# A transformer layer on eight cores: own-row results turned by half transposes, one first load, wide and own work in runs of four chunks

**Trace summary.** How to read it: one execution, slowest core, us unless ns; L and a number is a source line. 1 busy time by engine, 2 the same in 40 slices (tenths; PEclk the granted TensorE clock), 3 DMA queues, 4 the chain that set the end, 5 groups by cost and what they waited for, 6 DMA issues and landing times.

```text
span 631.0 us, 6357 instructions; the slowest of 8 cores (622.5 to 631.0 us)
## 1 busy us (share of the span) xinstructions
PE 563.1 (89%) x2530; PEld 299.2 (47%) x2530; DVE 172.3 (27%) x267; ACT 188.1 (30%) x312; POOL 56.8 (9%) x71
## 2 busy tenths in 40 slices
PE   2999999999999999999999999999996776777675
PEld 1776666766666666565743433343431221222121
DVE  2695466485524862134111000000000000000000
ACT  3845684756417662234120100101100000000000
POOL 3030030302301320012002000000000000000000
PEclk9999999999999999999868888888899999999999
DMA  8999999998687899999899999999999999999995
GB/s 242 312 339 339 332 311 333 329 326 263 205 269 246 269 319 316 341 321 333 279 316 335 327 349 342 344 325 324 341 342 339 333 336 334 340 338 338 341 334 196
DMA packets 29093, 198.71 MB, mean 315 GB/s; under 512 B 3288, under 2 KB 4184, under 8 KB 5768
## 3 DMA queue, kind: packets, MB, share of 16 engines
q1 hardware_dynamic: 27792, 195.38, 93.2%
q0 software_dynamic: 752, 2.27, 1.5%
q10 hardware_dynamic: 520, 0.66, 0.3%
HBM read 197.38 MB, written 0.92 MB: 314 GB/s over the span
## 4 chain that ended last, share of the span: by engine, by line
PE 67%; DMA 29%; SPq 1%; ACT 1%; DVE 1%; POOL 1%; issue 1%; DVEq 0%; ACTq 0%
PE acc L678 29%; DMA raw_R<-in_w_gate_up 16%; DMA raw_R<-in_w_down 11%; PE acc L666 10%; PE acc L668 9%; PE acc L667 9%; PE aux L691 3%; DMA raw_R<-in_w_in 2%; PE acc L691 2%; PE aux L702 1%; PE aux L745 1%; PE aux L762 1%; PE aux L770 1%; SPq L495 1%; PE aux L746 1%
## 5 line engine op out<-in xcount | busy, mean ns | idle before, releaser
L678 PE MATMUL acc<-raw_R,x2T 128*64 128x512 f32 x544 | 138.9, 658 | 20.1 <-DMA raw_R<-in_w_gate_up 20.1
L666 PE MATMUL acc<-w_hi,xT 128*128 128x512 f32 x256 | 107.1, 418 | 12.6 <-DVE xT L1188 12.6
L668 PE MATMUL acc<-w_hi,xT 128*128 128x512 f32 x256 | 102.0, 398 | 0.0
L667 PE MATMUL acc<-w_lo_R,xT 128*128 128x512 f32 x256 | 101.9, 398 | 0.0
L1507 DVE TENSOR_TENSOR w_lo_R<-raw_R,w_hi 128x1024 fp32r<-128x1024 f32 x63 | 80.2, 1285 | 77.9 <-ACT w_hi L1163 77.6
L678 PEld LDWEIGHTS acc<-raw_R,x2T 128*64 128x64 f32 x544 | 39.9, 148 | 107.7 <-issue 79.7
L1163 ACT ACTIVATE w_hi<-raw_R 128x1024 fp32r<-128x1024 f32 x63 | 64.5, 1049 | 13.0 <-DMA raw_R<-in_w_in 8.2
L666 PEld LDWEIGHTS acc<-w_hi,xT 128*128 128x128 f32 x256 | 49.2, 192 | 39.4 <-issue 26.7
L1478 DVE TENSOR_TENSOR hT<-gate,acc 128x256 f32<-128x256 f32 x11 | 4.6, 422 | 221.5 <-ACT gate L1137 221.5
L1132 ACT ACTIVATE accs<-acc,rs 128x512 f32<-128x512 f32 x22 | 15.1, 688 | 144.5 <-PE acc L678 144.5
L668 PEld LDWEIGHTS acc<-w_hi,xT 128*128 128x128 f32 x256 | 49.2, 192 | 11.3
(11 more groups left out here) (193 smaller groups left out, 415.6 us busy)
## 6 DMA issues: line engine op xcount, KB each, us to landing
raw_R<-in_w_gate_up SPq DMA_DIRECT2D x64, 1024.0 KB, 32.5
raw_R<-in_w_in SPq DMA_DIRECT2D x39, 1024.0 KB, 22.9
raw_R<-in_w_out SPq DMA_DIRECT2D x16, 1024.0 KB, 7.3
raw_X<-in_w_gate_up SPq DMA_DIRECT2D x16, 1024.0 KB, 32.3
raw_R<-in_w_down SPq DMA_DIRECT2D x15, 1024.0 KB, 33.6
raw_W<-in_w_gate_up SPq DMA_DIRECT2D x8, 1024.0 KB, 31.2
raw_R<-in_xk_w SPq DMA_DIRECT2D x4, 1024.0 KB, 6.3
raw_R<-in_xv_w SPq DMA_DIRECT2D x4, 1024.0 KB, 10.8
```

The costliest lines, as they stand in the source:

```text
L666: pe.matmul(to, x_h, hi[:, k, :], start=first, stop=False)
L667: pe.matmul(to, x_h, lo[:, k, :], start=False, stop=False)
L668: mm = pe.matmul(to, x_l, hi[:, k, :], start=False, stop=last)
L678: mm = pe.matmul(bank(g)[k * T:(k + 1) * T, :], stationary(g, tiles[n]), raw_of(c)[:, k, :], start=i == 0, stop=n >= len(tiles) - KT)
```

**Starting point.**

- median of 3 runs: 633.0 us (630.62 to 674.48)
- the profiled execution: 632.87 us
- its span on the slowest core (core 5): 631.0 us (all cores 622.5 to 631.0 us)
- PE busy: 563.1 us (89%)
- ACT, DVE, POOL busy: 188.1, 172.3, 56.8 us
- moved by DMA: 198.71 MB, mean 315 GB/s
- idle before own matmuls, for w_gate_up: 20.1 us in R slots, 5.5 us in X slots

**Task.**

```python
h = rmsnorm(x, attn_norm)
q, k, v, xr, yr = split(h @ w_in)                      # 2048 -> 5 x 1024
o_attn = diff_attention(rmsnorm(q), rmsnorm(k), v)     # 8 heads, bias, 64-token chunk-causal mask
o_rnn = rmsnorm(scan(gates(conv(xr))) * gelu(yr))      # causal conv of width 4, linear scan
x = x + concatenate([o_attn, o_rnn]) @ w_out
x = x + cross_attention(rmsnorm(x), mem, xq_w, xk_w, xv_w) @ xo_w   # 4 heads, 256 memory tokens
g, u = split(rmsnorm(x) @ w_gate_up)                   # 2048 -> 2 x 5632
x = x + (silu(g) * u) @ w_down
```

**Modification.** There are three parts. First, for the groups q, yr, or, oa, xq and xo the halves are added before the turn: ScalarE copies (and scales) only the lower 64 partitions to `accs`, VectorE adds the upper 64 from PSUM, and TensorE turns the sum by four transposes of 64 rows (`turn_half`); the feed-forward groups keep `turn`. This is 13 turns. Second, the first transfer brings the first weight tile and the first two tiles of x together, the second transfer the second weight tile, x follows in three loads instead of four, the column vectors go by ScalarE's queue, and the first chunk has its own order of conversion and matmul. Third, in the first stage wide and own groups alternate by four chunks. The diff, cut to its core:

```diff
-def by_pairs(a, b):
+def by_fours(a, b):
 
     a, b = chunks(a), chunks(b)
-    return [c for i in range(0, len(a), 2) for c in a[i:i + 2] + b[i:i + 2]]
-
-
-
-ORDER = chunks("xr0") + by_pairs("xr1", "q0") + by_pairs("k0", "yr0") + by_pairs("k1", "yr1") + by_pairs("v0", "q1")
+    return [c for i in range(0, len(a), 4) for c in a[i:i + 4] + b[i:i + 4]]
+
+
+
+ORDER = chunks("xr0") + by_fours("xr1", "q0") + by_fours("k0", "yr0") + by_fours("k1", "yr1") + by_fours("v0", "q1")
...
-PLACES = {**{f"R{n}": 64 + 8 * n for n in range(10)}, "R10": 196.875, "R11": 180.75, "R12": 188.75, "R13": 144, "R14": 204.875, "R15": 212.875,
+PLACES = {"R0": 120, "R7": 64, **{f"R{n}": 64 + 8 * n for n in (1, 2, 3, 4, 5, 6, 8, 9)}, "R10": 196.875, "R11": 180.75, "R12": 188.75, "R13": 144, "R14": 204.875, "R15": 212.875,
...
-X_LOADS = {0: (0, 2), 1: (2, 6), 2: (6, 10), 4: (10, 16)}
-X_LOAD_OF = [n for n, (a, b) in enumerate(X_LOADS.values()) for _ in range(a, b, KT)]
+X_LOADS = {0: (KT, 6), 2: (6, 10), 4: (10, KD)}
+X_LOAD_OF = [0] + [n + 1 for n, (a, b) in enumerate(X_LOADS.values()) for _ in range(a, b, KT)]
...
-        srcT = at(128, "srcT", [P, KD, S])
+        src = at(126, "src", [P, NB + KD * S])
+        head, srcT = src[:, 0:NB + KT * S], src[:, NB:NB + KD * S].rearrange("p (k t) -> p k t", t=S)
...
-            sp.dma_start(cols[:, :], A["cols"]).then_inc(cols_in, 16)
...
+                if c == 0:
+                    sp.dma_start(head, A["head"]).then_inc(x_in[0], 16)
+                    sp.dma_start(raw_tile(0, 1), A["head_2"]).then_inc(loaded[LOADED[0][0]], 16)
...
+            def first_wide():
+
+                for k in range(KT):
+                    hi, lo = w_hi[:, 0, k, :], lo_tile(0, k)
+                    to = [acc[b][:, :] for b, _ in BANKS["xr0"]]
+                    x_h, x_l = ([xT[:, k, o + b * P:o + (b + 1) * P] for b in range(TB)] for o in (0, LO))
+                    pe.wait_ge(hi_ready, k + 1)
+                    pe.wait_ge(x_hi, k + 1)
+                    for b in range(TB):
+                        pe.matmul(to[b], x_h[b], hi, start=k == 0, stop=False)
+                    pe.wait_ge(lo_ready, k + 1)
+                    for b in range(TB):
+                        pe.matmul(to[b], x_h[b], lo, start=False, stop=False)
+                    pe.wait_ge(x_lo, k + 1)
+                    for b in range(TB):
+                        mm = pe.matmul(to[b], x_l[b], hi, start=False, stop=False)
+                return mm
 
             def wide(g, i, c):
+                if c == 0:
+                    return first_wide()
...
+            def turn_half(to, n):
+
+                for f in range(4):
+                    mm = pe.transpose(to[:, f * T:(f + 1) * T], accs[0:T, n, f * P:(f + 1) * P], ident[0:T, 0:T])
...
-                    mm = turn(to, key[1] if kind == "d" else STAGE.index(g) % 2)
+                    if kind == "d":
+                        mm = turn(to, key[1])
+                    else:
+                        mm = turn_half(to, STAGE.index(g) % 2)
...
-                act.activation(accs[:, n % 2, :], bank(g)[:, :], ACT.Copy, scale=scale).then_inc(acc_free[BANKS[g][0][0]], 1)
+                act.activation(accs[0:T, n % 2, :], bank(g)[0:T, :], ACT.Copy, scale=scale).then_inc(half_ready, 1)
...
-                        to_accs(f"q{i}", dc(C_R2))
+                        to_accs(f"q{i}", dc(C_R2)[0:T])
...
+            act.dma_start(cols[:, :], A["cols"]).then_inc(cols_in, 16)
+            act.wait_ge(x_in[0], 16)
+            act.activation(w_hi[:, 0, 0], raw_tile(0, 0), ACT.Copy).then_inc(hi_ready, 1)
+            act.wait_ge(cols_in, 16)
+            split_input(0, pair(srcT, 0), x_hi, "attn_norm")
+            act.wait_ge(loaded[LOADED[0][0]], LOADED[0][1])
+            act.activation(w_hi[:, 0, 1], raw_tile(0, 1), ACT.Copy).then_inc(hi_ready, 1)
...
+            def add_half(g, scale):
+
+                n = STAGE.index(g)
+                dve.wait_ge(half_ready, n + 1)
+                b, at = BANKS[g][0][0], accs[0:T, n % 2, :]
+                if scale is None:
+                    dve.tensor_tensor(at, acc[b][T:2 * T, :], at, ALU.add).then_inc(acc_free[b], 1)
+                else:
+                    dve.scalar_tensor_tensor(out=at, in0=acc[b][T:2 * T, :], scalar=scale, in1=at, op0=ALU.mult, op1=ALU.add)\
+                       .then_inc(acc_free[b], 1)
+
+            def own_halves(c):
+                for i in range(2):
+                    if c == LAST[f"q{i}"] + LEAD:
+                        add_half(f"q{i}", dc(C_R2)[0:T])
...
+                for j in range(4):
+                    if c == LAST[f"or{j}"] + LEAD:
+                        add_half(f"or{j}", None)
+                    if c == LAST[f"oa{j}"] + LEAD:
+                        add_half(f"oa{j}", None)
+                    if c == X3_C[j] + 1:
+                        add_half(f"xo{j}", None)
+                if c == LAST["xq"] + LEAD:
+                    add_half("xq", factor("x2")[0:T])
...
+                own_halves(c)
...
+        maps |= {"head": np.ascontiguousarray(np.concatenate([first[:, 0, :], x[:, :KT].reshape(P, -1)], axis=1))}
+        maps |= {f"x{a}": np.ascontiguousarray(x[:, a:b].reshape(P, -1)) for a, b in X_LOADS.values()}
```

More of the change, by code:

```diff
@@ L107 @@
 END = len(ORDER)
-BY_TILE = (0, END - 1)
 AT = {c: n for n, c in enumerate(ORDER)}
@@ L369, in build @@
         aux_done, aux_free = ([sem(f"{n}{i}") for i in range(2)] for n in ("aux_done", "aux_free"))
-        joined = sem("joined")
-        cols_in, x_in, mem_in = sem("cols_in"), [sem(f"x_in{i}") for i in range(len(X_LOADS))], [sem(f"mem_in{i}") for i in range(2)]
+        joined, half_ready = sem("joined"), sem("half_ready")
+        cols_in, x_in, mem_in = sem("cols_in"), [sem(f"x_in{i}") for i in range(len(X_LOADS) + 1)], [sem(f"mem_in{i}") for i in range(2)]
         bias_src_in, small_in, gates_in = sem("bias_src_in"), sem("small_in"), sem("gates_in")
@@ L415, in factor, with half_of, raw_tile, lo_tile @@
             return rs[:, k:k + 1]
+        def half_of(c):
+            h = ORDER[c][1] % 2
+            return 1 - h if pair_of(c) == pair_of(0) else h
         def raw_of(c):
-            h = ORDER[c][1] % 2
+            h = half_of(c)
             return raw[SLOT[pair_of(c)]][:, KT * h:KT * (h + 1)]
         def lo_of(c):
-            h = ORDER[c][1] % 2
+            h = half_of(c)
             return w_lo[SLOT[pair_of(c)]][:, KT * h:KT * (h + 1)]
+        def raw_tile(c, k):
+            return src[:, 0:NB] if (c, k) == (0, 0) else raw_of(c)[:, KT - 1 - k if c == 0 else k]
+        def lo_tile(c, k):
+            return lo_of(c)[:, KT - 1 - k if c == 0 else k]
         def pair(src, j):
@@ L489, in _ @@
                 n = col0 // NB * (ROWS[weight] // (2 * KT * P)) + tiles[KT * i] // (2 * KT)
-                if pair_of(c) in HALVED:
+                if c == 0:
+                    sp.dma_start(head, A["head"]).then_inc(x_in[0], 16)
+                    sp.dma_start(raw_tile(0, 1), A["head_2"]).then_inc(loaded[LOADED[0][0]], 16)
+                elif pair_of(c) in HALVED:
                     h = i % 2 * KT * NB
@@ L497, in _ @@
                     a, b = X_LOADS[c]
-                    sp.dma_start(srcT[:, a:b, :], A["x"][:, a:b, :]).then_inc(x_in[X_LOAD_OF[a // KT]], 16)
+                    sp.dma_start(srcT[:, a:b, :].rearrange("p k t -> p (k t)"), A[f"x{a}"]).then_inc(x_in[X_LOAD_OF[a // KT]], 16)
             for j in range(2):
@@ L622, in stationary, with needs @@
                 return xo[:, t, :]
-            def needs(g, i):
+            def needs(g, i, c):
                 if i == 0:
@@ L647, in needs, with ready @@
                     pe.wait_ge(mul_done, i // 2 + 1)
[L649 to L655, removed]
+            def ready(g, i, c):
+                if g == "xr0":
+                    pe.wait_ge(x_lo, KT * (i + 1))
+                pe.wait_ge(lo_ready, KT * (WIDE_AT[c] + 1))
+            def first_wide():
[14 more added lines that the diff above has]
+                return mm
             def wide(g, i, c):
+                if c == 0:
+                    return first_wide()
+                ready(g, i, c)
                 hi, lo = w_hi[:, WIDE_AT[c] % RING], lo_of(c)
@@ L660, in wide @@
                     t = GROUPS[g][2][KT * i + k]
-                    ready(g, i, c, k)
                     first, last = i == 0 and k == 0, i == KC - 1 and k == KT - 1
@@ L839, in _ @@
             for c, (g, i) in enumerate(ORDER):
-                needs(g, i)
+                needs(g, i, c)
                 (wide if g in WIDE else own)(g, i, c).then_inc(w_used, 1)
@@ L1082, in steps @@
                     if c == LAST[f"yr{i}"] + LEAD:
-                        to_accs(f"yr{i}", dc(C_R2))
+                        to_accs(f"yr{i}", dc(C_R2)[0:T])
                     if c == LAST[f"v{i}"] + LEAD:
@@ L1120, in steps @@
                     act.wait_ge(rs_ready, FACTORS["x2"][2])
-                    to_accs("xq", factor("x2"))
```

(23 more changed lines are left out.)

**After the run.** Run time stayed within half a per cent, down by 0.32%.

The changed kernel takes 631.04 us (median of 20 runs) against 632.75 us for the kernel before in the same comparison; the ratio is 0.9968, 95% interval 0.9954 to 0.9983. That is 2.0 us faster, where 7 us were forecast. The ratio leaves out the executions in which the chip ran slower (two before, four after), the medians do not, so their difference is 1.7 us. Its profiled execution spans 629.2 us on the slowest core (621.9 to 629.2 us).

A forecast was written before the change was run, and what follows sets the result against it. TensorE bounds the first stage, DMA the end. Turns 6 us, start 1.5 us and fewer changes of matmul kind 1.6 us, less 2 us for waits, gave about 7 us saved: 626 us, range 617 to 633 us.

The forecast's parts named there:

- the mechanism at the end of the kernel: At the end DMA is the limit; bytes stay the same, so TensorE savings count only where they shorten DMA's pause.
- the alternation by fours: First stage, wide and own groups alternating by four chunks: 1.6 us saved, against 2 us taken off for waits.
- 2 us of waits: Small steps keep chunk numbers; some get own chunks of 1 us where longer wide ones stood before: 2 us taken off.
- Half turns: 13 turns, each from 1.04 to about 0.45 us, save 7.7 us of TensorE time; 6 us counted at the end.
- start: First matmul, waiting until 12.33 us, starts about 2 us earlier with weight and x in one transfer; 1.5 us counted.
- The saving of the fours: First stage: 8 fewer changes between wide and own matmuls each way, 0.50 against about 0.40 us per change, save 1.6 us.
- the additions would be hidden: In own-group turns, ScalarE's copy and VectorE's addition, about 0.6 us each, hide behind two to three chunks of matmuls.
- partly: TensorE time saved after about 225 us counts only in part at the end; all saved before it counts.

**Why the prediction was wrong.**

The direction was right, and so was the mechanism at the end of the kernel: the change is faster, TensorE's position sets the end as long as DMA is held back by full slots, and 631.04 us lies within 617 to 633 us. The size was wrong, 2.0 us instead of 7, and the failing step is the alternation by fours, put at 1.6 us saved less 2 us of waits. Half turns (5.2 us measured, 6 forecast) and start (0.6 us, 1.5 forecast, neither excluded) make up less of the miss.

**Main cause: the alternation by four chunks cost 3.1 us, against 0.4 us forecast.** With it alone in the kernel before, the ratio of the times is 1.0049 (1.0034 to 1.0064). The parts alone are 0.9917 (half turns), 1.0049 (fours) and 0.9990 (start); their product is 0.9956, and the whole change measured 0.9968 (0.9954 to 0.9983). The small steps keep their places as chunk numbers, and an own chunk passes in about 1.0 us, a wide one of 12 matmuls 0.23 us apart in 2.8 us. Between the second product of the attention scores and the turning of the first attention weights stood one own and two wide chunks, and now stand three own ones. So steps that had wide chunks before them lost the time in which other engines did their part:

- The turning of the first attention weights waits 2.1 us for the chain of maximum, exponential and reciprocal on VectorE and ScalarE. Before there was no wait. The rows below show that the chain itself is not all of it: the exponentials end at 145.67 us, but the reciprocal comes at 147.86 us, because VectorE first waits for ScalarE to convert the next wide weights and makes their low parts (1.23 us). In the kernel before, core 7, the reciprocal followed the exponentials at once (147.65 and 147.69 us). Behind the hole the clock of TensorE falls to 0.50 of full speed, 1.2 GHz of 2.4, until about 152 us on core 7, in 7 of 8 cores.
- The turn of the second half of xr lands on the last gate products. The same two PSUM banks serve both, and eight transposes take 2.3 us (with the fours alone from 74.64 us to 76.91 us on core 7, a wait of 1.0 us among them) instead of 0.8.

ScalarE and VectorE ahead of the 2.1 us wait; changed kernel, core 7:

```profile
145.48 0.19 ACT L1031 ACTIVATION_READ_ACCUMULATOR lg<-lg,sm 128x1 f32 x1
145.57 1.99 ACT L1203 ACTIVATE w_hi<-raw_R 128x1024 fp32r<-128x1024 f32 x2
...
146.72 1.23 DVE L1572 TENSOR_TENSOR w_lo_R<-raw_R,w_hi 128x1024 fp32r<-128x1024 f32 x1 [6.07 <-ACT w_hi L1203]
147.86 0.16 DVE L1442 RECIPROCAL sm<-sm 128x2 f32<-128x2 f32 x1
```

This is what the matmuls looked like behind the 2.1 us hole, and where the clock had come back; the same core:

```profile
148.73 1.77 PE L810 MATMUL aux<-two_w,lg 128*128 128x64 f32 x8 [2.13 <-DVE two_w L1445]
150.26 0.77 PE L697 MATMUL acc<-w_hi,xT 128*128 128x512 f32 x1
150.83 0.63 PE L698 MATMUL acc<-w_lo_R,xT 128*128 128x512 f32 x1
...
153.14 0.39 PE L699 MATMUL acc<-w_hi,xT 128*128 128x512 f32 x1
153.37 0.39 PE L697 MATMUL acc<-w_hi,xT 128*128 128x512 f32 x1
```

The starts are 0.43 us apart at 1.2 GHz and 0.23 us at 2.4 GHz. From 148.73 us to 150.26 us and on to 153.14 us are 1.53 and 2.88 us; the same steps took 0.81 and 1.93 us on core 7 of the changed kernel with two small steps placed later (told below), whose clock stayed at 1.00. So the slower clock cost about 1.7 us behind a hole of 2.1 us. The Trainium skill, "TensorE: Matmul & The Clock Gate", section "HAM oscillation — how this bites in real kernels", describes the same course, for longer waits: a wait between stretches of matmuls lets the clock fall to half, and the next stretch begins slow. The trace agrees in 7 of 8 cores, with a hole of 2.1 us and 0.50 behind it; in the eighth, behind the same hole, the clock stayed at 1.00.

Two checks hold this up. With the xr turn moved two chunks later and the first attention turning one chunk later, and all else of the change kept, the kernel took 625.08 us, ratio 0.9923 (0.9899 to 0.9947). Waits of 1.5, 0.2 and 1.2 us took the place of those of 2.1 and 1.0 us. At 289 us TensorE gained 2.8 us: a sum of squares, the small matmul behind group oa3, starts at 283.0 instead of 285.8 us. Of this 0.4 us was there already at 49 us; the rest came from the xr turn in one piece, from a clock that stayed at 1.00 in all 8 cores, and from somewhat shorter waits; how it divides among the three was not measured by a run of its own. And the half turns alone reached 0.9917: with the two steps moved, fours and start together add nothing to them that can be measured (0.9923).

**The saving of the fours was overrated.** The prediction took 8 fewer changes of kind in each direction. In TensorE's order up to the last wide matmul there are 34 each way instead of 40, 6 fewer, because small float32 steps interrupt wide runs as well: where runs of wide and own chunks alone would give 8 fewer, the steps give 2 back. At about 0.1 us each (starts 0.33 instead of 0.23 us apart at a change) that is 1.2 us. An estimate for the fours alone: 3.1 us of new waits, 0.5 us for the rest of the broken-up turn and 0.8 us for the clock (1.7 us in 4 of 8 cores), less 1.2 us, are 3.2 us. Measured were 2.7 us at the sum of squares behind oa3 (291.8 instead of 289.1 us, mean of the cores).

**The half turns: nearly the right gain, with a wrong count.** The forecast took 0.6 us for each of 13 turns, 7.7 us of which 6 would reach the end. A turn fell from 1.04 to 0.39 us, and with the half turns alone TensorE was 7.1 us ahead at the same sum of squares, with 12 of the 17 behind it, and the kernel 5.2 us faster at the end (interval 4.1 to 6.4). That the forecast 6 us lies in this interval is in part luck: the same working with 17 turns, 10 us of which 6/7.7 come through, gives 7.8 us. The four transposes appear as 4 records where the products with `two` were 8. The Trainium skill, "TensorE: Matmul & The Clock Gate", section "Terms", calls transpose mode 4 times faster for float32; here a turn with 64 instead of 128 rows went 2.7 times as fast, from 1.04 to 0.39 us. The forecast that the additions would be hidden held: with the half turns alone TensorE has no new wait, though each copy takes 0.58 us and each addition 0.69 us. These lines are of the changed kernel, by groups:

```profile
L1317 DVE TENSOR_TENSOR accs<-acc,accs 64x512 f32<-64x512 f32 x12 | 8.3, 693 | 19.5 <-ACT accs L952 19.4
L728 PE MATMUL aux<-ident,accs 64*128 64x64 f32 x68 | 7.6, 234 | 0.0
L952 ACT ACTIVATE accs<-acc 64x512 f32<-64x512 f32 x12 | 7.0, 581 | 11.4 <-PE acc L709 11.4
```

**What counts behind 225 us.** The forecast said "partly", and that held: with the last nine half turns alone the kernel was 1.9 us faster (ratio 0.997, 0.9959 to 0.9981), because DMA, which had run at 1.00 of its time from 250 to 300 us, was held back once more, to 0.95, from 300 to 350 us (core 7 of the kernel before), and ran through at 1.00 only then. Behind 350 us, where DMA does not pause, savings on TensorE should not come out at the end; no run tried that by itself.

**The start: near the forecast on TensorE, too small to see at the end.** Forecast were 1.5 us. With the new start alone TensorE began 4.5 us earlier (7.1 instead of 11.5 us, mean of the cores) and kept 1.3 us of that (47.4 instead of 48.7 us at a small matmul behind the first groups; executions with the same start and order differ by 0.4 us there). The second chunk's weights reached ScalarE no earlier (11.6 and 11.8 us), and behind the hole that this leaves, 1.7 to 4.0 us long, the matmuls ran at the half clock in 6 of 8 cores. In the changed kernel, which has the fours as well, less was left of the lead: that matmul came at 49.7 us, against 50.1 us with the fours alone. At the end the ratio with the new start alone was 0.999 (0.9975 to 1.0006), which excludes neither 0 nor 1.5 us.

**What to carry to other kernels.**

Where small dependent steps are placed by position in an order of large matmul chunks, a regrouping of the chunks changes the time before each step; list, for each step, the microseconds that now stand between it and its producer, and move the steps with the chunks. Look also at what ScalarE and VectorE have ahead of the step in their own order: here it was the splitting of the next wide weights. A wait of 2 us inside a dense matmul stretch can cost nearly twice itself, since the clock can fall behind it. And while DMA is held back by full slots, time saved on TensorE counts in good part at the end (7.1 us ahead became 5.2 us with the half turns alone), but only up to the point from which DMA runs without a pause (350 us in the kernel before).

**What was not expected of the hardware.**

- One hole of 2.1 us in matmul work that had run without a gap was enough for the granted clock to fall to 0.50, in 7 of 8 cores of one kernel and 4 of 8 of another; with two steps moved, a wait of 1.5 us left it at 1.00 in all eight. The length of a hole alone does not decide: near the start, a hole of 1.8 us lowered the clock on core 3 of the kernel before (0.88 from 12 to 26 us), and one of 2.4 us on core 0 with the new start alone did not (1.00).
- The hole that the new start leaves (3.9 us on core 7 with the start alone) also took the clock down, 0.67 from 16 to 22 us. With the hole closed, by letting the first matmul wait for the second chunk's parts, the clock read 1.00, but the small matmul behind the first groups came 3.5 us later (50.9 instead of 47.4 us). One reason is that the first matmuls of every execution looked at stand 0.43 us apart, while the profile's clock column says 1.00. These two are of the kernel before, core 5:

```profile
13.32 0.63 PE L668 MATMUL acc<-w_hi,xT 128*128 128x512 f32 x1
13.75 0.63 PE L666 MATMUL acc<-w_hi,xT 128*128 128x512 f32 x1
```

So for the start of a kernel the spacing of matmuls tells the rate, and the granted clock does not.
